# Half of gate and up of experts 1 to 14 by seven products in place of eight, with two of four weight sums by accumulating transfers

### What is the reference?

```python
def expert_choice_ffn(x, w_router, w_gate, w_up, w_down):
    ...
    aff = jax.nn.softmax((tok @ w_router).astype(jnp.float32), axis=-1)
    gate, idx = lax.top_k(aff.T, cap)          # 16 experts, 128 tokens each
    xe = jnp.take(tok, idx, axis=0)
    h = jax.nn.silu(jnp.einsum('ecd,edf->ecf', xe, w_gate)) * jnp.einsum('ecd,edf->ecf', xe, w_up)
    ye = jnp.einsum('ecf,efd->ecd', h, w_down) * gate[..., None].astype(x.dtype)
    out = jnp.zeros_like(tok).at[idx.reshape(-1)].add(ye.reshape(-1, D))
    return out.reshape(B, S, D)

# x = layer_norm(x); mix = token_mixer(x); x = layer_norm(ALPHA * x + mix)
# ff = expert_choice_ffn(x); x = layer_norm(ALPHA * x + ff)
```

### What was edited?

Experts 0 and 15 stay as they were. For experts 1 to 14 the 8 column blocks of gate and up form two quads of four. The activations of an expert form a 2 x 2 block matrix (two token groups by two depth halves), and in each quad the weights of two of the column blocks form another, b11, b12, b21, b22; their product takes seven products of 12 matmuls in place of eight. The other two column blocks of the quad go as before (n0 to n3). The scheme needs four sums of weights (t1 to t4). t1 and t2 come from accumulating transfers that GpSimd issues into the tile that holds b12, t3 and t4 from VectorE. Each of the sums is split into high and low parts like a chunk of weights, so 11 operands a quad are split where 8 were. Four sums of activations are made and split once for an expert. Partial products are copied from PSUM by ScalarE and added by VectorE. The raw ring has six places; the scatter sends from the tile that the gather fills, and the buffers of the last norm move.

```diff
+        HOMES = 6
-        w_raw = sb("w_raw", [P, RING, CHUNK])
+        w_raw = sb("w_raw", [P, HOMES, CHUNK])
...
+        FIRST, SEVEN, LAST = "first", "seven", "last"
+        SEVEN_OPS = ("b11", "b21", "t1", "n0", "t2", "n1", "t3", "n2", "b22", "t4", "n3")
+        SEVEN_HOME = {"b11": 0, "b12": 1, "b21": 2, "b22": 3, "n0": 4, "n1": 5, "n2": 6, "n3": 7,
+                      "t1": 1, "t2": 1, "t3": 0, "t4": 2}
+        SEVEN_LOADS = ((2, 0), (1, 0), (2, 1), (1, 1), (0, 0), (0, 1), (3, 0), (3, 1))
+        SEVEN_BLOCK = (1, 2, 0, 3)
+        SEVEN_FREE = (6, 8, 9, 8, 3, 5, 7, 10)
+        SEVEN_HOMES = (0, 1, 2, 3, 4, 5, 4, 5, 0, 4, 1, 3, 2, 5, 2, 5, 2, 4, 0, 1, 2, 3, 4, 5)
+        SEVEN_DONE = (1, 2, 3, 4, 5, 7, 8, 9, 10, 11, 13)
+        XA_HOME = (1, 2, 3, 0)
+        PER = len(SEVEN_OPS)
+        PAIR_GU = SEVEN_DONE[-1]
+        QUADS = FBLK // 4
+        OPS = {FIRST: NCHUNK, SEVEN: QUADS * PER + KF // 2, LAST: NCHUNK}
+        N_UP = {FIRST: NUP, SEVEN: QUADS * PER, LAST: NUP}
+        SLOT_OF = {FIRST: tuple(c % RING for c in range(NCHUNK)), LAST: tuple(c % RING for c in range(NCHUNK)),
+                   SEVEN: tuple(n % RING for n in range(OPS[SEVEN] - RING)) + tuple(range(RING))}
...
+        def summed(e, q, i):
+
+            if i <= 2:
+                return t_acc, 64 * QUADS * e + (64 * (q - QUADS) + 32 * i)
+            return t_sum, 2 * QUADS * e + (2 * (q - QUADS) + i - 2)
+
+        def expert_steps(eng, ordinary, seven):
+
+            ordinary(0, FIRST)
+            with eng.Fori(1, E - 2) as e:
+                seven(e)
+            seven(E - 2)
+            ordinary(E - 1, LAST)
+
...
+        CHAIN = (bank_gu[0], bank_y[2])
+        SECOND = (bank_gu[1], bank_y[3])
+        OTHER = (bank_gu[2], bank_gu[2])
+        PLAIN = ((bank_y[0], bank_y[1]), (bank_gu[0], bank_gu[1]))
...
         @block.sync
...
+            def stage_e7(e):
+                for q in range(QUADS):
+                    for i, (f, kh) in enumerate(SEVEN_LOADS):
+                        load_up(SEVEN, e, 8 * q + i, 4 * q + SEVEN_BLOCK[f], kh)
+                for m in range(KF // 2):
+                    load_down(SEVEN, e, m, 4 * (m // 4) + SEVEN_BLOCK[m % 4])
+
+            expert_steps(sp, stage_e, stage_e7)
...
         @block.tensor
...
+            def product(bank, a, wh, wl, start, stop):
+                for kk in range(KC):
+                    ah, al = a(kk)
+                    for q, (s, w) in enumerate(((ah, wh), (ah, wl), (al, wh))):
+                        last = nc.tensor.matmul(bank, s, w[:, kk, :], start=start and kk == 0 and q == 0,
+                                                stop=stop and kk == KC - 1 and q == 2, skip_group_check=True)
...
+            def mixed(i):
+                low = s_l_a if i < 2 else s_l_b
+                return lambda kk: (s_h[:, i, kk, :], low[:, i % 2, kk, :])
...
+            def seven_products(e, q):
+                def ready(i):
+                    pe.wait_ge(w_lo, w_base(e) + (PER * q + i + 1))
+                    return halves_of(SLOT_OF[SEVEN][PER * q + i])
...
+                written(0)
+                if q:
+                    pe.wait_ge(y_ready, GROUPS * e)
+                product(CHAIN[q], quad(0, 0), *ready(0), True, True)
+                if q:
+                    hidden_transposes(e, 4 * q - 2)
+                product(SECOND[q], quad(1, 0), *ready(1), True, True)
+                pe.wait_ge(s_split, 2 * e)
+                product(OTHER[q], mixed(0), *ready(2), True, True)
+                if q:
+                    hidden_transposes(e, 4 * q - 1)
+                ready(3)
+                if not q:
+                    pe.wait_ge(y_ready, GROUPS * e - 1)
+                plain(PLAIN[q][0], 0, 0, SLOT_OF[SEVEN][PER * q + 3], False)
+                plain(PLAIN[q][1], 0, 1, SLOT_OF[SEVEN][PER * q + 3], True)
+                copied(1)
+                added(1)
+                product(CHAIN[q], mixed(1), *ready(4), False, True)
+                ready(5)
+                plain(PLAIN[q][0], 1, 0, SLOT_OF[SEVEN][PER * q + 5], True)
+                plain(PLAIN[q][1], 1, 1, SLOT_OF[SEVEN][PER * q + 5], True)
+                copied(2)
+                product(CHAIN[q], mixed(3), *ready(6), False, True)
+                hidden_transposes(e, 4 * q)
+                written(2)
+                ready(7)
+                plain(PLAIN[q][0], 0, 0, SLOT_OF[SEVEN][PER * q + 7], False)
+                plain(PLAIN[q][1], 0, 1, SLOT_OF[SEVEN][PER * q + 7], True)
+                added(2)
+                product(OTHER[q], mixed(2), *ready(8), False, True)
+                copied(3)
+                product(CHAIN[q], quad(1, 1), *ready(9), False, True)
+                ready(10)
+                plain(PLAIN[q][0], 1, 0, SLOT_OF[SEVEN][PER * q + 10], True)
+                hidden_transposes(e, 4 * q + 1)
+                plain(PLAIN[q][1], 1, 1, SLOT_OF[SEVEN][PER * q + 10], True)
...
         @block.scalar
...
+            def w_hi_copy(kind, e, n):
+                c = load_of(kind, n)
+                if kind == SEVEN and n < N_UP[SEVEN] and SEVEN_OPS[n % PER][0] == "t":
+                    act.wait_ge(*summed(e, n // PER, int(SEVEN_OPS[n % PER][1])))
+                else:
+                    act.wait_ge(*landed(kind, e, c))
+                free = used(kind, e, n)
+                if free is not None:
+                    act.wait_ge(*free)
+                nc.scalar.activation(w_h[:, SLOT_OF[kind][n], :], w_raw[:, HOME_OF[kind][c], :], ACT.Copy).then_inc(w_hi, 1)
...
+                    def part(n, done, src):
+                        act.wait_ge(gu_done, gu_base(e) + (PAIR_GU * q + done))
+                        act.wait_ge(hf_ready, GROUPS * FBLK * e + (n0 - 2 if q else 0))
+                        nc.scalar.activation(partial[:, n, :], src, ACT.Copy).then_inc(part_copied, 1)
...
+                    part(0, 1, CHAIN[q])
+                    hi(0)
+                    if q:
+                        hidden_hi(e, 4 * q - 2, False)
+                    hi(1)
+                    hi(2)
+                    if q:
+                        hidden_hi(e, 4 * q - 1, False)
+                    hi(3)
+                    part(1, 5, CHAIN[q])
+                    hi(4)
...
         @block.vector
...
+            def weight_sum(e, q, to, one, two, op):
+                dst, a, b = (w_raw[:, SEVEN_HOMES[8 * q + SEVEN_HOME[name]], :] for name in (to, one, two))
+                nc.vector.tensor_tensor(dst, a, b, op).then_inc(t_sum, 1)
+
+            def sum_3(e, q):
+                dve.wait_ge(*summed(e, q, 2))
+                weight_sum(e, q, "t3", "t2", "b11", ALU.subtract)
+
+            def sum_4(e, q):
+                weight_sum(e, q, "t4", "t2", "b21", ALU.add)
...
+            def mixed_sums(e):
+                a22, a11, a12, a21 = (xa[:, i, :] for i in range(4))
+                nc.vector.tensor_tensor(a22, a22, a21, ALU.subtract)
+                nc.vector.tensor_tensor(a21, a11, a21, ALU.subtract)
+                dve.drain()
+                nc.vector.scalar_tensor_tensor(a11, a22, -1.0, a11, ALU.mult, ALU.subtract)
+                dve.drain()
+                nc.vector.scalar_tensor_tensor(a12, a12, -1.0, a11, ALU.mult, ALU.subtract).then_inc(s_sum, 1)
+
+            def mixed_lo(e):
+                dve.wait_ge(s_hi, e + 1)
+                for low, i in ((s_l_a, 0), (s_l_b, 2)):
+                    nc.vector.tensor_tensor(low.rearrange("p i k t -> p (i k t)"), xa[:, i:i + 2, :].rearrange("p i t -> p (i t)"),
+                                            s_h[:, i:i + 2, :, :].rearrange("p i k t -> p (i k t)").bitcast(f32),
+                                            ALU.subtract).then_inc(s_split, 1)
+
...
+                    def add_part(n, copy, done, src):
+                        dve.wait_ge(part_copied, 3 * QUADS * e + (3 * (q - QUADS) + copy))
+                        dve.wait_ge(gu_done, gu_base(e) + (PAIR_GU * q + done))
+                        nc.vector.tensor_tensor(partial[:, n, :], partial[:, n, :], src, ALU.add).then_inc(part_added, 1)
...
+                    if q:
+                        lo(0)
+                        hidden_lo(e, 4 * q - 2)
+                    else:
+                        lo(0)
+                    add_part(0, 1, 2, SECOND[q])
+                    sum_3(e, q)
+                    lo(1)
+                    lo(2)
+                    if q:
+                        hidden_lo(e, 4 * q - 1)
+                    lo(3)
+                    sum_4(e, q)
+                    lo(4)
+                    hidden_free(e, 4 * q)
+                    for g in range(GROUPS):
+                        hidden(e, n0 + g, hf[:, 0, g, :], PLAIN[q][g][:, FB:2 * FB], False)
+                    lo(5)
+                    add_part(2, 3, 8, OTHER[q])
+                    hidden_lo(e, 4 * q)
+                    lo(6)
+                    hidden_free(e, 4 * q + 1)
```

(169 more changed lines are left out.)

338 lines of the change are left out of this document (217 added, 121 removed).

### What does the profiler show before the change?

The page is one execution under the profiler, slowest core; times in us unless marked ns, Lnnn a source line. Parts: engine busy times, 40 slices in busy tenths (PEclk is TensorE's granted clock), DMA queues, the critical chain, the costliest instruction groups (busy, mean ns, idle before and its releaser), DMA issues.

```text
span 3129.2 us, 42895 instructions
## 1 busy us (share of the span) xinstructions
PE 3053.4 (98%) x15752; PEld 2583.3 (83%) x15752; DVE 1836.8 (59%) x1963; ACT 1439.4 (46%) x1807; POOL 415.4 (13%) x373
## 2 busy tenths in 40 slices
PE   8999999999949999999999999999999999999998
PEld 7998989878848888888888888888888888888886
DVE  6546999976664454545545554454545545455478
ACT  3126888851124444444444444444444444444466
POOL 2544242301130001010000001000010000001000
PEclk9999999999979999999999999999999999999999
DMA  6332100123345656565665656566565656656586
GB/s 215 118 111 60 35 8 31 55 79 124 119 165 184 202 193 215 180 210 187 214 212 184 209 186 214 180 210 213 188 213 176 215 188 211 208 184 214 184 273 242
DMA packets 371428, 532.58 MB, mean 170 GB/s; under 512 B 36624, under 2 KB 311824, under 8 KB 371344
## 3 DMA queue, kind: packets, MB, share of 16 engines
q1 hardware_dynamic: 356464, 488.47, 46.3%
q0 software_dynamic: 10656, 38.80, 4.8%
q10 hardware_dynamic: 4224, 4.19, 0.4%
HBM read 470.59 MB, written 60.82 MB: 170 GB/s over the span
## 4 chain that ended last, share of the span: by engine, by line
PE 86%; issue 4%; DVE 4%; POOLq 2%; POOL 1%; DVEq 1%; ACT 1%; DMA 0%; SPq 0%; ACTq 0%
PE ps_gu L1029 45%; PE ps_y L1067 22%; PE ps_o L892 6%; PE ps_pv L831 3%; PE ps_t L819 3%; PE ps_x L1043 2%; PE ps_s L737 1%; PE ps_s L736 1%; DVE nmax L1520 1%; POOLq L1873 1%; PE ps_x L1006 1%; POOLq L1865 1%; POOL qkv L1879 1%; POOL rot L1868 0%; POOLq L1870 0%
## 5 line engine op out<-in xcount | busy, mean ns | idle before, releaser
L1705 DVE TENSOR_TENSOR w_l<-w_raw,w_h 128x2048 fp32r<-128x2048 f32 x380 | 871.2, 2293 | 767.6 <-ACT w_h L1344 767.6
L1344 ACT ACTIVATE w_h<-w_raw 128x2048 fp32r<-128x2048 f32 x384 | 734.2, 1912 | 587.2 <-PE ps_gu L1029 370.6
L1029 PE MATMUL ps_gu<-w_h,x_h 128*128 128x512 f32 x2048 | 808.2, 395 | 0.0
L1029 PE MATMUL ps_gu<-w_h,x_l 128*128 128x512 f32 x2048 | 798.5, 390 | 0.0
L1029 PE MATMUL ps_gu<-w_l,x_h 128*128 128x512 f32 x2048 | 797.6, 389 | 0.0
L1029 PEld LDWEIGHTS ps_gu<-w_h,x_l 128*128 128x128 f32 x2048 | 384.4, 188 | 81.8
L1029 PEld LDWEIGHTS ps_gu<-w_l,x_h 128*128 128x128 f32 x2048 | 385.0, 188 | 76.5
L1029 PEld LDWEIGHTS ps_gu<-w_h,x_h 128*128 128x128 f32 x2048 | 384.7, 188 | 76.7
L1067 PE MATMUL ps_y<-w_h,hh 128*128 128x512 f32 x1024 | 322.8, 396 | 0.0
L1067 PE MATMUL ps_y<-w_l,hh 128*128 128x512 f32 x1024 | 316.3, 390 | 0.0
L1067 PE MATMUL ps_y<-w_h,hl 128*128 128x512 f32 x1024 | 315.9, 390 | 0.0
(11 more groups left out here) (303 smaller groups left out, 3986.6 us busy)
## 6 DMA issues: line engine op xcount, KB each, us to landing
w_raw<-in_w_gate SPq DMA_DIRECT2D x256, 512.0 KB, 3.5
w_raw<-in_w_up SPq DMA_DIRECT2D x256, 512.0 KB, 4.6
w_raw<-in_w_down SPq DMA_DIRECT2D x128, 1024.0 KB, 4.9
xin<-in_x SPq DMA_DIRECT2D x16, 512.0 KB, 5.6
xln_d<-xln SPq DMA_DIRECT2D x16, 512.0 KB, 5.2
res<-xln_d SPq DMA_DIRECT2D x16, 512.0 KB, 3.3
h_d<-hid SPq DMA_DIRECT2D x16, 512.0 KB, 2.6
acc_d<-acc SPq DMA_DIRECT2D x16, 512.0 KB, 2.6
```

What stands on the lines that cost most here:

```text
L1029: last = nc.tensor.matmul(out_gu, a[:, k, tok], w[:, kk, :], start=k == 0 and q == 0, stop=k == KD - 1 and q == 2)
L1344: nc.scalar.activation(w_h[:, c % RING, :], w_raw[:, c % RING, :], ACT.Copy).then_inc(w_hi, 1)
L1705: nc.vector.tensor_tensor(w_l[:, c % RING, :], w_raw[:, c % RING, :], w_h[:, c % RING, :].bitcast(f32), ALU.subtract).then_inc(w_lo, 1)
```

### How fast was the old version?

| what | value |
|---|---|
| median of 3 runs | 3128.95 us (3128.41 to 3133.68) |
| span of the profiled execution, first to last instruction | 3129.2 us |
| TensorE, VectorE, ScalarE, GpSimd busy over the span | 98%, 59%, 46%, 13% |
| share of TensorE on the chain that ended last | 86% |
| two middle experts (1800 to 2068 us): TensorE, VectorE, ScalarE busy | 268.0, 133.7, 116.7 of 268 us |
| granted TensorE clock there | 1.00 of full speed |
| share of the transfer engines' time used there | 62% and 61% |

### Faster or slower?

Slower: a run takes 5.5% more time than it did.

The changed kernel took 3301.09 us (median of 4 runs, 3293.04 to 3311.68) against 3129.24 us before: a ratio of 1.0549, 95% interval 1.053 to 1.0569. The change costs 172 us. From one expert to the next (taken at the last transposes of the next expert's tokens, mean over the middle experts) it is now 148.5 us where it was 136.4 us; without the 24 matmuls and with nothing else it would be 130.9 us, which makes 3053 us for the kernel.

The account below looks back on a forecast made before the run. TensorE was taken to set the time. Removing 76 us of matmuls would leave 3053 us; about 35 us given back through waits for transfer sums and VectorE's order made 3088 us, range 3054 to 3150.

Parts of the forecast that it names:

- The saving: Gate-and-up matmuls on TensorE: 24 of 384 an expert go, 5.45 us, 76 us over 14 experts, all on the path.
- The load of VectorE: Splits add 13.8 us an expert, sums and small work about 18 us; about 38 us in 43 us of TensorE a quad.
- the wait for the transfers: TensorE waiting for t2: 1 to 1.5 us for each of 28 quads, about 35 us with what VectorE's order adds.
- the time of one sum: Accumulating transfer making t2 after t1's split: estimated 10 to 14 us, needed about 11 us later.
- a sum of 17 us: Transfer sum among the loads: at this length each quad waits some 5.5 us, 154 us against 76 us saved.
- slower case: Transfer sums taking 17 us among the loads: kernel ends near 3207 us; chance of slower 0.18.
- VectorE's order: VectorE's work in fixed order behind waits: its addition counted within the about 35 us given back, with no separate size.

### Why was the prediction wrong?

The kernel was forecast to get 41 us faster, to 3088 us, and got 172 us slower, to 3301 us. The main cause: two of the four weight sums of a quad, t1 and then t2, are made by accumulating transfers that stand in series with the splits (the making of high and low parts on ScalarE and VectorE), and TensorE waits for what comes behind them. With the same transfers issued into a spare tensor in DRAM and awaited by nobody but their issuer, the kernel took 3102 us; with the transfers left out, 3097 us (in both, the splits take b12 as it was loaded, and the two sums are missing from the output). So some 200 us come from waiting for them, the lower clock after a wait included.

**The saving was right.** The forecast took away 24 matmuls of 0.227 us an expert, 76 us over 14 experts. TensorE ran 336 instructions fewer, and with the transfers out of the way the kernel did end below the one before.

**The load of VectorE was right in size.** About 99 us an expert follow from the forecast's terms, 97.8 us were measured. The forecast also said that VectorE is near its limit, in fixed order. With the two sums made by VectorE in place of the transfers, 4 x 2.29 us an expert and 128 us of work in all, the kernel took 3246 us, 148 us above the kernel with neither; since VectorE was busy for 74% of the time there, this is not its load alone: its order, and the loads and splits that it waits for, have a part too, and how they share was not measured. Even without any transfer an expert keeps a wait of 2.4 us, which with what follows it takes 3.2 us an expert (134.1 us against the 130.9 us that the saving alone would leave of 136.4) and some 44 of the 76 us.

**The step that failed is the wait for the transfers.** The forecast set the time of one sum, 10 to 14 us, against about 11 us from the end of t1's split to TensorE's need of t2, and so had 1 to 1.5 us of waiting a quad, some 35 us in all. The time of the transfer from t1 to t2 was about right: from the end of t1's split to the landing of t2 it took 9.4 us in the first quad and 11.0 us in the second (means over the middle experts). But only the second of a quad's two transfers was counted, and each quad by itself. In the trace they are links of one path: the first quad's t2 (8.1 us), the splits behind it, the load of the second quad's b12 (the block to which both transfers add) into the place that they free (6.5 us), its first transfer (14.8 us, while loads freed at the same time shared the engines), a split, its second transfer (9.3 us), a split. TensorE was idle for 12.4 us a middle expert, 2.9 us in the first quad and 9.6 us in the second, so some 174 us over 14 experts in place of 35.

**That a sum of 17 us would be needed for a loss was wrong.** The forecast's slower case, 3207 us, had TensorE wait 5.5 us in each quad, which is near the average of what it did, but no sum took 17 us. Three links that are each a few microseconds longer are enough. With transfers that copy and do not add, the three awaited ones were shorter by 2.7, 5.0 and 4.0 us (for the first and the third from the end of t1's split to the landing: 6.7 against 9.4 us and 7.0 against 11.0 us; for the second from the start of its issue: 10.3 against 15.3 us). TensorE's idle time fell by 9.0 us an expert, an expert took 136.4 us in place of 148.5, and the kernel fell to 3131 us, level with the one before. The second of the three is no longer on the chain in that run, so their sum, 11.7 us, does not prove that all of the 12.1 us came by these three links.

**The clock was not in the sum, and VectorE's order had no price of its own.** VectorE and ScalarE work in a fixed order, so a split that waits for a transfer also holds back hidden products that TensorE needs at the second quad's start. With those products put first the kernel took 3274 us, 27 us less; TensorE's idle time fell by only 0.7 us an expert, some 10 us in all, and most of the rest goes with the higher clock (0.98 over the middle experts in place of 0.96), since one long wait is left of two. For after a long wait TensorE runs at a lower granted clock, 0.52 over the 5.7 us that followed a wait of 6.4 us. The Trainium skill, "TensorE: Matmul & The Clock Gate", section "HAM oscillation — how this bites in real kernels", describes this, a loop that waits for a transfer in each turn and begins each turn at the lower clock; the trace agrees, with that 0.52. An expert takes 148.5 us, 17.5 us more than 130.9 us, and 12 to 13 us of it are idle time. Most of the rest is this clock: in a middle expert 7.4 us of TensorE's work ran at the lower of its two levels (1.2 GHz), and at the upper one it would have taken about half, so some 3.7 us are an estimate of what the clock cost.

**What was tested and did not explain it.** With a place of its own for the second quad's b12, so that its load and first transfer run early, the kernel took 3318 us. The wait at the second quad's start fell from 6.7 to 2.4 us, but the first quad's second transfer then took 12.2 us and TensorE waited there. Why that transfer got slower was not tried by itself; the load into the new place was issued 0.2 us before it, and the transfer engines' share over it was 1.00 where it had been 0.88.

### What carries over to other kernels?

A transfer put in place of an engine's operation frees the engine but brings a latency; ask which splits, places and later transfers hang on it, and add up the whole path around the loop rather than compare one transfer with one room. A run in which the same transfers are issued and awaited by nobody tells latency from bandwidth in one step: here 3102 us against 3301 us. Look at the granted clock beside the idle time: the runs here with 11.7, 11.9 and 12.4 us of idle time an expert took 3274, 3318 and 3301 us, at mean clocks of 0.98, 0.95 and 0.96 in the middle experts. Dropping matmuls pays only if the engines that prepare their operands still run ahead: here VectorE was 51% busy in the middle experts before and 72% with the new operands alone, and four more operations of 2.29 us an expert then cost 10.6 us an expert, more than their own 9.2 us.

### What did the runs show of the hardware?

An accumulating transfer cost more than a copy of the same size from the same queue: the later half of a megabyte landed in 8.8 against 5.6 us, the issue on GpSimd took 3.2 against 1.6 us for the pair, and the queue held 24.8% of the engines for 37.75 MB against 16.1% for 40.90 MB (gathers and scatters, a third of either amount, included). The sums went in packets of 1 KB and the copies in packets of 4 KB. The size of the packets is not all of it: in the kernel after, a 1 KB packet of a sum held an engine for 105 ns on average, a 1 KB packet of a weight load for 51 ns. The Trainium skill, "DMA: Bandwidth & Descriptors", section "Bandwidth", gives 6.15 us for 1 MB issued by GpSimd into SBUF, as the span in which the transfer engines are busy, without the issue. The copies here, 5.6 us from the second half's issue beside other loads, are near that, and the accumulating ones, 8.8 us, are not.

The weight loads had bandwidth enough even so: with the transfer engines 84% busy and the loads of half a megabyte at 8.0 us, an expert took 134.1 us, to a tenth of a microsecond what it took without these transfers.
